# Six products of ones at TensorE's start, a first weight tile split in four pieces, and a new order of the first products

### What is the reference?

```python
def rms_norm(x, g):
    x32 = x.astype(jnp.float32)
    y = x32 * lax.rsqrt(jnp.mean(x32 * x32, axis=-1, keepdims=True) + RMS_EPS)
    return (y * g.astype(jnp.float32)).astype(x.dtype)
...
        h = rms_norm(x, norm_mix[l])
        p = h @ w_in[l]
        p_a, p_b, p_c, p_d = jnp.split(p, splits, axis=-1)
        y_a = rwkv7_mixer(p_a[..., :N_RWKV_SHIFT], ...)
        y_b = conformer_conv_mixer(c_val, c_glu, c_gate, ...)
        y_c = hgrn2_mixer(g_q, g_f, g_i, g_gate, ...)
        y_d = stick_breaking_mixer(s_q, s_k, s_v, s_gate)
        y = jnp.concatenate([y_a, y_b, y_c, y_d], axis=-1).astype(x.dtype)
        x = x + y @ w_out[l]
        hx = rms_norm(x, norm_xattn[l])
        mn = rms_norm(mem, norm_mem[l])
        x = x + memory_cross_attention(hx, mn, xattn_wq[l], xattn_wk[l], xattn_wv[l], xattn_wo[l])
    return rms_norm(x, norm_final)
```

### Which lines change?

TensorE gets six float32 products of the block `X_ONES` with itself, broadcast to 512 columns, into the bank `last`, ahead of everything else; VectorE sets that block as its first instruction and signals it. The first weight tile is split in four quarters of 128x256 instead of two halves of 128x512, each with a high and a low part and a count of its own. `splits_of` gives the new counts for the waits. In `OPENING` the step a0 moves ahead of x1.

```diff
+WARM = 6
...
-OPENING = "x0 x1 a0 a1 x2 a2 b0 x3 b1 b2 x4 b3 a3 c0 a4 x5 x6 a5 c1 c2 c3 x7 b4 b5 S c4 b6 a6 c5 c6 c7 b7 a7"
+OPENING = "x0 a0 x1 a1 x2 a2 b0 x3 b1 b2 x4 b3 a3 c0 a4 x5 x6 a5 c1 c2 c3 x7 b4 b5 S c4 b6 a6 c5 c6 c7 b7 a7"
...
+        def splits_of(half):
+            return half + 1 + min(half + 1, 2)
...
                 if j >= 2:
-                    sp.wait_ge(sem("w_split"), j - 1)
+                    sp.wait_ge(sem("w_split"), splits_of(j - 2))
...
-                    hi, lo = (w[:, b % SPLIT_SLOTS, 4 * q:4 * q + 4, :] for w in (whi, wlo))
-                    done(pool, nc.gpsimd.tensor_scalar(hi, wraw[:, q], 1.0, 1.0, ALU.mult, ALU.mult), "w_hi")
-                    done(pool, nc.gpsimd.tensor_tensor(lo, wraw[:, q], hi.bitcast(F32), ALU.subtract), "w_split")
+                    parts = 1 if b else 2
+                    for part in range(parts):
+                        of = slice(part * 4 // parts, (part + 1) * 4 // parts)
+                        hi, lo = (w[:, b % SPLIT_SLOTS, 4 * q + of.start:4 * q + of.stop, :] for w in (whi, wlo))
+                        done(pool, nc.gpsimd.tensor_scalar(hi, wraw[:, q, of], 1.0, 1.0, ALU.mult, ALU.mult), "w_hi")
+                        done(pool, nc.gpsimd.tensor_tensor(lo, wraw[:, q, of], hi.bitcast(F32), ALU.subtract), "w_split")
...
+            pe.wait_ge(sem("ones_set"), 1)
+            for _ in range(WARM):
+                mm(last[:, :], B[:, X_ONES, 0:P], B[:, X_ONES, 0:P].unsqueeze(1).broadcast_to([P, 4, P]), start=True, stop=True)
...
                 if h == 0 and k % 4 == 0:
-                    pe.wait_ge(sem("w_split"), 2 * n + k // 4 + 1)
+                    pe.wait_ge(sem("w_split"), splits_of(2 * n + k // 4) - (n == 0))
+                elif h == n == 0 and k % 2 == 0:
+                    pe.wait_ge(sem("w_split"), splits_of(k // 4))
...
+            ok(V.memset(B[:, X_ONES, 0:P], 1.0 / D), "ones_set")
...
-            ok(V.memset(B[:, X_ONES, 0:P], 1.0 / D))
```

### What does the profiler show before the change?

One profiled execution on the slowest core, in us unless ns is written; L12 is line 12 of the kernel. 1 busy time (PEld: TensorE's weight loads), 2 busy tenths in 40 slices (PEclk: granted clock), 3 DMA queues, 4 the chain that ended last, 5 costly groups with the idle time before them and its releaser, 6 DMA issues.

```text
span 451.0 us, 11069 instructions; the slowest of 8 cores (444.8 to 451.0 us)
## 1 busy us (share of the span) xinstructions
PE 413.0 (92%) x4634; PEld 318.6 (71%) x4634; DVE 269.4 (60%) x507; ACT 194.7 (43%) x348; POOL 63.2 (14%) x55
## 2 busy tenths in 40 slices
PE   1899989997999989999999999979699899999994
PEld 0466756765889877868977887756468787489951
DVE  2875587979984424342879865666867875411202
ACT  4542404628586321301874343722765666241312
POOL 3960070063000602012004000000000000000000
PEclk9999996999999999999999999969799999999998
DMA  7685030430026620103600021000663566991001
GB/s 212 164 238 192 1 89 7 129 82 23 0 93 189 177 64 5 47 3 94 188 1 1 3 96 49 4 1 1 197 224 98 189 228 208 305 351 71 1 0 47
DMA packets 13009, 45.95 MB, mean 102 GB/s; under 512 B 1568, under 2 KB 1696, under 8 KB 11424
## 3 DMA queue, kind: packets, MB, share of 16 engines
q1 hardware_dynamic: 12960, 45.25, 32.0%
HBM read 44.72 MB, written 0.52 MB: 100 GB/s over the span
## 4 chain that ended last, share of the span: by engine, by line
PE 80%; DVE 10%; issue 3%; POOL 2%; ACT 2%; DMA 2%; SPq 0%; DVEq 0%; ACTq 0%; POOLq 0%
PE bank L939 12%; PE bank L921 9%; PE bank L923 7%; PE bank L922 7%; PE units L951 6%; PE units L1349 3%; PE units L1267 3%; PE bank L951 3%; DVE A L1692 2%; PE bank L897 2%; PE bank L899 2%; PE bank L898 2%; PE units L1040 2%; PE units L1308 2%; PE bank L1308 2%
## 5 line engine op out<-in xcount | busy, mean ns | idle before, releaser
L921 PE MATMUL bank<-act_hi,whi 128*128 128x512 f32 x168 | 75.9, 452 | 2.9 <-DVE A L1778 2.5
L922 PE MATMUL bank<-act_lo,whi 128*128 128x512 f32 x168 | 67.5, 402 | 0.0
L923 PE MATMUL bank<-act_hi,wlo 128*128 128x512 f32 x168 | 67.3, 401 | 0.0
L1383 ACT ACTIVATE A<-A 128x64 f32<-128x64 f32 (+4 forms) x78 | 46.6, 597 | 37.4 <-DVE A L1692 20.1
L849 POOL TENSOR_SCALAR whi<-wraw 128x512 fp32r<-128x512 f32 x24 | 25.2, 1048 | 176.6 <-PE bank L923 99.1
L951 PE MATMUL units<-A 64*64 64x64 f32 x1536 | 43.4, 225 | 5.1 <-DVE A L1948 2.6
L951 PEld LDWEIGHTS units<-A 64*64 64x64 f32 x1536 | 38.4, 138 | 13.4 <-issue 11.8
L921 PEld LDWEIGHTS bank<-act_hi,whi 128*128 128x128 f32 x168 | 32.5, 193 | 18.2 <-issue 5.9
L939 PE MATMUL bank<-h_own,loose 128*128 128x128 f32 (+1 forms) x288 | 41.8, 290 | 1.5 <-issue 1.5
L939 PEld LDWEIGHTS bank<-h_own,loose 128*128 128x128 f32 x288 | 36.6, 191 | 3.9 <-issue 2.5
L923 PEld LDWEIGHTS bank<-act_hi,wlo 128*128 128x128 f32 x168 | 32.6, 194 | 7.7
(11 more groups left out here) (293 smaller groups left out, 763.0 us busy)
## 6 DMA issues: line engine op xcount, KB each, us to landing
loose<-in_w_tiles SPq DMA_DIRECT2D x34, 512.0 KB, 4.4
wraw<-in_w_tiles SPq DMA_DIRECT2D x24, 256.0 KB, 4.2
A<-in_x SPq DMA_DIRECT2D x8, 512.0 KB, 6.6
w_out_sb<-in_w_out SPq DMA_DIRECT2D x4, 1024.0 KB, 11.5
wq_sb<-in_wq SPq DMA_DIRECT2D x4, 1024.0 KB, 12.3
wo_sb<-in_wo SPq DMA_DIRECT2D x4, 1024.0 KB, 21.1
A<-in_mem SPq DMA_DIRECT2D x2, 512.0 KB, 4.2
x<-in_own SPq DMA_DIRECT2D x1, 512.0 KB, 6.3
```

What stands on the lines that cost most here:

```text
L921: mm(bank, wh, act_hi[:, k, cols], start=k == 0, stop=False)
L922: mm(bank, wh, act_lo[:, k, cols], start=False, stop=False)
L923: ins = mm(bank, wl, act_hi[:, k, cols], start=False, stop=k == KT - 1)
L1383: return nc.scalar.activation(out, in_, func, **kw)
```

### How fast was the old version?

| what | value |
|---|---|
| median of 3 runs (lowest to highest) | 453.93 us (451.24 to 460.05) |
| time of the profiled execution | 452.74 us |
| span of its slowest core, core 7 (all cores) | 451.0 us (444.8 to 451.0) |
| TensorE busy, share of the span | 413.0 us, 92% |
| VectorE, ScalarE, GpSimd busy | 269.4, 194.7, 63.2 us |
| chain that ended last, by engine | PE 80%, DVE 10%, issue 3%, POOL 2%, ACT 2%, DMA 2% |
| TensorE busy from 0 to 12 us | 2.97 us of 12 |
| TensorE busy from 12 to 24 us | 10.62 us of 12 |
| TensorE busy from 24 to 42 us | 18.00 us of 18 |
| granted TensorE clock from 0 to 60 us, and from 60 to 80 us | 1.00, and 0.83 |

### Faster or slower?

New time over old: 1.018, so slower.

The changed kernel takes 460.9 us in the median of 4 runs (460.46 to 492.85), the kernel before 452.65 us beside it (451.24 to 460.05). The ratio is 1.018, 95% interval [1.013, 1.023]: slower by 1.8%, where 454.2 us and no difference had been forecast. In the run of 492.85 us four cores were granted less of the clock and took 475 to 491 us; it does not enter the ratio. The profiled execution took 460.54 us. The spans of its cores have a mean of 454.4 us, against 447.9 us before; core 7 is the slowest in both, with 458.8 and 451.0 us.

What follows compares the result with a forecast made beforehand. The prediction took TensorE to set the pace from 20.14 us, with b0 waiting for GpSimd and starting 0.3 to 0.6 us later. The sum, +0.4 us on 453.9, gave 454.2 us, range 450.8 to 457.6 us.

Steps and rivals of the forecast that it cites:

- its own sum: Whole kernel: the change adds 0.4 us to 453.9 us, less than the spread of the runs.
- The bound: Opening: TensorE sets the pace from 20.14 us, so only whether step b0 can start before then matters.
- warming TensorE: Start of the kernel: a warmed TensorE should pass x0 and x1 about 1 us sooner.
- starting the first tile's step a0 early: Opening: with quarters a0 could start near 10.8 us instead of waiting for the half tile until 12.45 us.
- The price of four more GpSimd instructions: GpSimd before b0: a gap of 0.08 us each, four cost 0.3 us, or up to 0.6 us; b0 that much later.
- The forecast's way to slower: Opening: all six products at half speed until 13.6 us, b0 near 21.1 us, time 455.0 us.
- The change acts on the first 20 us: Whole kernel: the change acts only there; afterwards TensorE sets the pace, busy for all of 24 to 42 us.
- The six products fit the idle time: TensorE's start: six products take 6 us, from about 1.4 to 8 us, or 9.5 us with two at half speed.

### Why was the prediction wrong?

The prediction said 454.2 us, no difference (its own sum, 0.4 us on 453.93, gives 454.3). The measured ratio is 1.018 [1.013, 1.023], 460.9 us against 452.65 us. Two causes make up the 6.5 us by which the cores end late in the mean, both shown by a kernel that had one without the other. The cut of the first weight tile into four pieces makes GpSimd, the engine that splits the weights, late for the second tile (2.8 us). The 24 TensorE instructions of the six products move the places at which TensorE must wait for its code (3.7 us).

**The bound, right.** The forecast said that nothing before b0 counts, the first TensorE step on the second weight tile, since that step waits for GpSimd's splits; warming TensorE and starting the first tile's step a0 early would be given back there. So it was: on core 7, a0 started 0.8 us sooner (11.86 us, not the forecast 10.8 us), and b0, behind a wait of 2.58 us for GpSimd, 1.1 us later.

**The price of four more GpSimd instructions, wrong by far.** The step that failed is "the gap between two of its instructions is 0.08 us, so four cost 0.3 us, or up to 0.6 us". In the mean of the cores b0's weights were ready 2.8 us later (21.5 instead of 18.7 us). The forecast looked at the gap, and not at what the 1.48 us of a 128x512 high part is made of. Of these, 0.62 us are its own. The other 0.86 us are a wait for the VectorE instruction that was running: GpSimd's instruction ended 0.48 us after that one. The two engines take turns, and each further GpSimd instruction adds a turn in which it waits for VectorE. The wait is as long as what is left of the VectorE instruction, mostly 0.86 us here, for a piece of 128x256 (1.26 against 0.40 us) and of 128x128 (1.15 against 0.30 us) as for the whole. While VectorE has work, one more instruction of GpSimd therefore costs about 1.1 us: 0.86, some 0.2 that every piece has of its own (two pieces of 0.40 us against a whole of 0.62 us) and 0.08 for the gap. Four would cost 4.4 us by that; the 2.8 us are less, as VectorE was idle for part of the time. The trace of before had both prices for the same shape, 1.48 us at 12.5 us beside VectorE and 0.62 us at 58.1 us:

```profile
58.10 0.62 POOL L849 TENSOR_SCALAR whi<-wraw 128x512 fp32r<-128x512 f32 x1 [26.25 <-PE bank L923]
```

With the four pieces alone, and no products of ones, the cores were 2.8 us late in the mean at the end of the opening (62 us). With all of the change but the four pieces they were 0.6 us late, and with the whole change 3.4 us.

**The clock, not foreseen in the opening.** Behind the longer wait for b0, 5 of 8 cores ran 3.4 us at half the clock, from 21 to 23 us on; with the four pieces alone it was 4 of 8, in the same place. In the kernel before, no core fell below full clock between 16.4 us and 67 us. From b0, 2.4 us late, to the sum of squares, 3.4 us late, that is 1.0 us (5 x 3.4 / 2 / 8 = 1.1). The products of ones worked as meant: on core 7 TensorE was at full clock from 5.6 us instead of 13.6 us, and x0 and x1 took 2.2 us instead of 3.7 us. The forecast's way to slower, all six at half clock, did not come about. But with them and without the four pieces, TensorE fell to half clock again from 11 to 14 us on 6 of 8 cores, and b0 started 0.6 us late.

**"The change acts on the first 20 us", wrong.** This step failed too. The six products fit the idle time, as forecast: they ended at 8.7 us, inside the forecast 8 to 9.5 us. But they are 24 instructions of TensorE, and the forecast put these at nothing. In the kernel before, with six products of an eighth of the columns at the start, the cores were 0.2 us late after the opening, and the mean core lost 3.6 us between 146 and 183 us; the whole change loses 3.7 us there; with the four pieces and no products it is 0.0 us. In that stretch TensorE's pauses of over 0.9 us grew from 1.6 to 4.4 us on the mean core. In eight kernels they fall only on instruction records 256 apart, and each ends 1.2 to 1.6 us after a packet of 16384 bytes of code has landed; there are 37 such packets for 9559 records. So TensorE waits for its code at the end of a packet. The Trainium skill ("Advanced Engine Details and Errata", section "ISA Cache") has 16 KB and 256 instructions for one line of that memory; the spacing of 256 agrees. Adding instructions ahead moves these ends to other work. With 64 very small products, 256 instructions, the ends fall on the old work again: that kernel was 4.2 us late over the whole run in the mean of the cores, of which 3.8 us were lost before 146 us. With 70 products, 24 instructions more, it was 7.9 us, of which 4.9 us were lost before. The rest of the 3.7 us is half clock again: 30.6 us summed over the 8 cores between 140 and 170 us, against 3.4 us before, which is up to (30.6 - 3.4) / 8 / 2 = 1.7 us for a core.

**What stays open.** Why a packet of code comes 4 us late at one end and 1 us late at another is shown only in part. After the change the packet for the longest pauses started 6.4 us after the packet end before it had been passed, in the mean of the cores, against 3.8 us in the kernel before. The DMA engines were 96% busy with weight loads in 5 us of that stretch (97% in the same 5 us before the change), and from 172 to 200 us, where they were 7 to 9% busy, half of the packets started within 0.8 us. This invites the guess that the code waits behind data; no run tested it. Each kernel was read from one profiled execution, and single cores lose between 1.6 and 8.8 us with six small products, so differences of about 1 us between kernels are not sure. The kernel with the four pieces alone was 9.2 us slower than the kernel before on the same chip, while the mean of its cores was only 3.7 us longer; its slowest core was not explained.

### What carries over to other kernels?

Before an instruction of GpSimd is cut into pieces, look for its shape in the trace once with VectorE idle and once with VectorE at work. If it ends a fixed time after VectorE's instruction, it waits for that one, and every piece will wait again. A wait that the split is to shorten is worth nothing if the next wait behind it, here that of the second tile, is on the same engine. Instructions that fill idle time also occupy code: after such a change compare the "issue" waits of dense stretches far behind it, not only the stretch that was changed.

### What did the runs show of the hardware?

- GpSimd and VectorE took turns. A float32 split that began beside a VectorE instruction of 128x1024 ended, in nearly every case, a fixed time after that instruction: 0.26 to 0.27 us for the high part of 128x256, 0.48 us for that of 128x512, 0.16 us for that of 128x128. It mostly took 0.3 to 1.1 us more than alone, most often 0.85 to 0.86 us. VectorE's instructions grew too, from 1.28 us alone to as much as 2.20 us. The Trainium skill ("SBUF — State Buffer", section "SBUF: two separate sides") has it that one engine holds the shared ports for a whole instruction; the fixed distances agree.
- TensorE paused for 0.9 to 4.6 us behind record numbers 1722, 1978, 2234 and 2490, in eight kernels on more than one chip, whatever work stood there, and went on 1.2 to 1.6 us after a packet of 16384 bytes of code had landed.
- 24 instructions at the start of the kernel, done in 2.8 us of otherwise idle time, cost the mean core 3.6 us some 140 us later.
- A TensorE that was busy from 1.05 us and then waited 1.9 us for a0 was granted half its clock from 11.7 us (core 7, with the change but not its four pieces). In the kernel before, with TensorE idle to 9 us on core 7, the first products ran at half clock, until 12.7 to 16.4 us, and no core fell below full clock from there to 67 us.
